# Sample rows of the output projection and the down projection: two column blocks at once, on columns 0-63 and 64-127 of the array

## The diff under test

The sample tile takes two column blocks in one unit. Its matmuls alternate: block n goes to partitions 0-63 of a PSUM bank and block n + 1 to partitions 64-127 of the same bank, that is to columns 0-63 and columns 64-127 of the array. The stationary operand is the same 128 x 64 block for both, loaded once for each. A step then has 32 + 2 = 34 units. In the output projection the sample units stand behind the eighth tile of blocks 0 and 2; in a down step they are the last two units. VectorE adds the two halves of such a unit with two instructions.

```diff
-N_DN = 36 * (NFG - 1)
-DN_WIDE = 108
+N_DN = 34 * (NFG - 1)
+DN_WIDE = 102
 LN1_READY = {0: 2, 2: 5, 4: 8}
-LN1_T_WO = {4: 0, 6: 1, 8: 2}
+LN1_T_WO = {4: 0, 6: 1, 7: 2}
 LN1_T_GU = {0: [3], 1: [4, 5], 2: [6], 3: [7, 8]}
 RES_REGION = [2, 1, 7, 3, 4, 5, 6, 0]
 RES_ORDER = [0, 1, 2, 3, 4, 5, 6, 8, 7]
-WO_ADDS = [0, 1, 2, 3, 4, 5, 6, 8, 9, 10, 11, 12, 13, 7] + list(range(14, 36))
+WO_UNITS = [(0, t) for t in range(9)] + [(1, t) for t in range(8)] + [(2, t) for t in range(9)] + [(3, t) for t in range(8)]
+N_WO = len(WO_UNITS)
+WO_LAST = N_WO - 8
+WO_ADDS = [0, 1, 2, 3, 4, 5, 6, 8, 9, 10, 11, 12, 13, 7] + list(range(14, N_WO))
 WO_K = [0, 1, 2, 3, 4, 5, 6, 8, 9, 10, 11, 12, 13, 14, 7, 15]
...
 def dn_first(g):
-    return 36 * g if g < NFG - 1 else 36 * (NFG - 2)
+    return 34 * g if g < NFG - 1 else 34 * (NFG - 2)
 
 
 def dn_tile(x, last):
 
-    return (x % 4, x // 4) if last else (x // 9, x % 9)
+    if x >= 32:
+        return 2 * (x - 32), 8
+    return (x % 4, x // 4) if last else (x // 8, x % 8)
+
+
+def columns(n, t):
+
+    return [n, n + 1] if t == 8 else [n]
 
 
 def wo_bank(m):
-    return m % 8 if m < 27 else m % 4
+    return m % 8 if m < WO_LAST else (m - WO_LAST) % 4
+
+
+def wo_before(m):
+
+    return max(x for x in range(m) if wo_bank(x) == wo_bank(m))
+
+
+def wo_done(n):
+
+    return max(m for m, (first, t) in enumerate(WO_UNITS) if n in columns(first, t))
...
 def dn_bank(m):
-    return 4 + m % 2 if m < DN_WIDE else 4 + m % 4
+    return 4 + m % 2 if m < DN_WIDE else 4 + (m - DN_WIDE) % 4
...
-            for n in range(4):
-                for t, (c0, R) in enumerate(OWN_TILES):
-                    m = 9 * n + t
-                    if m == 0:
-                        e.wait_ge(b_y.sem, b_y.at[(7, 0)])
-                    elif m == 4:
-                        e.wait_ge(a_lg.sem, a_lg.at[(7, 2)])
-                    elif m == 5:
-                        e.wait_ge(a_out.sem, a_out.at[(7, 2)])
-                    if m >= 27:
-                        e.wait_ge(wo_ad.sem, wo_ad.at[m - 4 if m >= 31 else 26])
-                    elif m >= 8:
-                        e.wait_ge(wo_ad.sem, wo_ad.at[m - 8])
-                    for k in WO_K:
-                        if t == 0 and k % 8 == 0:
-                            w_wait(e, U_WO + 2 * n + k // 8)
-                        if k == 7 and m in (0, 4):
-                            e.wait_ge(a_out.sem, a_out.at[(7, m // 4)])
-                        elif k == 15 and m == 0:
-                            e.wait_ge(b_y.sem, b_y.at[(7, 2)])
-                        ins = e.matmul(ps[:R, wo_bank(m), :], lhsT=aT[:, k, c0:c0 + R], rhs=unit_view(U_WO + 2 * n + k // 8)[:, k % 8, :],
+            for m, (n, t) in enumerate(WO_UNITS):
+                c0, R = OWN_TILES[t]
+                if m == 0:
+                    e.wait_ge(b_y.sem, b_y.at[(7, 0)])
+                elif m == 4:
+                    e.wait_ge(a_lg.sem, a_lg.at[(7, 2)])
+                elif m == 5:
+                    e.wait_ge(a_out.sem, a_out.at[(7, 2)])
+                if m >= 8:
+                    e.wait_ge(wo_ad.sem, wo_ad.at[wo_before(m)])
+                for k in WO_K:
+                    if k == 7 and m in (0, 4):
+                        e.wait_ge(a_out.sem, a_out.at[(7, m // 4)])
+                    elif k == 15 and m == 0:
+                        e.wait_ge(b_y.sem, b_y.at[(7, 2)])
+                    for i, col in enumerate(columns(n, t)):
+                        u = U_WO + 2 * col + k // 8
+                        if k % 8 == 0 and ((n, t) in ((0, 0), (2, 0)) or i == 1):
+                            w_wait(e, u)
+                        ins = e.matmul(ps[64 * i:64 * i + R, wo_bank(m), :], lhsT=aT[:, k, c0:c0 + R], rhs=unit_view(u)[:, k % 8, :],
                                        start=(k == 0), stop=(k == 15))
-                    ins.then_inc(wo_fm.sem)
-                    if n == 3 and t in LN1_T_WO:
-                        ln1_T(LN1_T_WO[t])
+                ins.then_inc(wo_fm.sem)
+                if n == 3 and t in LN1_T_WO:
+                    ln1_T(LN1_T_WO[t])
...
-                for x in range(36):
+                for x in range(34):
                     m = dn_first(g) + x
                     n, t = dn_tile(x, last)
                     c0, R = OWN_TILES[t]
...
                     elif m >= 2:
                         e.wait_ge(f_ad.sem, f_ad.at[m - 2])
                     for i, (gg, kc) in enumerate(chunks):
-                        ins = e.matmul(ps[:R, dn_bank(m), :], lhsT=actT[gg % 2][:, kc, c0:c0 + R],
-                                       rhs=unit_view(ud + i // 2)[:, i % 2, 512 * n:512 * (n + 1)],
-                                       start=(i == 0), stop=(i == len(chunks) - 1))
+                        for half, col in enumerate(columns(n, t)):
+                            ins = e.matmul(ps[64 * half:64 * half + R, dn_bank(m), :], lhsT=actT[gg % 2][:, kc, c0:c0 + R],
+                                           rhs=unit_view(ud + i // 2)[:, i % 2, 512 * col:512 * (col + 1)],
+                                           start=(i == 0), stop=(i == len(chunks) - 1))
                     ins.then_inc(f_dn.sem)
...
             def wo_add(m):
-                n, t = m // 9, m % 9
+                n, t = WO_UNITS[m]
                 R = OWN_TILES[t][1]
-                rs = resid[t][:R, 512 * n:512 * (n + 1)]
                 e.wait_ge(wo_fm.sem, wo_fm.at[m])
                 if n == 0:
                     e.wait_ge(r_b.sem, r_b.at[t])
-                tensor(rs, rs, ps[:R, wo_bank(m), :], ALU.add).then_inc(wo_ad.sem)
-
-            def wo_stats(m):
-                n, t = m // 9, m % 9
+                for i, col in enumerate(columns(n, t)):
+                    rs = resid[t][:R, 512 * col:512 * (col + 1)]
+                    ins = tensor(rs, rs, ps[64 * i:64 * i + R, wo_bank(m), :], ALU.add)
+                ins.then_inc(wo_ad.sem)
+
+            def wo_stats(m, cols=None):
+                n, t = WO_UNITS[m]
                 R = OWN_TILES[t][1]
                 e.wait_ge(wo_ad.sem, wo_ad.at[m])
-                return e.bn_stats(out=stn[:R, t, n, :], in_=resid[t][:R, 512 * n:512 * (n + 1)])
+                for col in cols or columns(n, t):
+                    ins = e.bn_stats(out=stn[:R, t, col, :], in_=resid[t][:R, 512 * col:512 * (col + 1)])
+                return ins
...
             def ln1_in(t):
                 R = OWN_TILES[t][1]
-                wo_add(27 + t)
-                wo_stats(27 + t).then_inc(n_bn.sem)
+                if t < 8:
+                    wo_add(WO_LAST + t)
+                    wo_stats(WO_LAST + t).then_inc(n_bn.sem)
+                else:
+                    wo_stats(WO_LAST - 1, [3]).then_inc(n_bn.sem)
...
             def add_down(m, n, t):
                 R = OWN_TILES[t][1]
-                rs = resid[t][:R, 512 * n:512 * (n + 1)]
                 e.wait_ge(f_dn.sem, f_dn.at[m])
-                if m < 36:
+                if m < 34:
                     e.wait_ge(n_bf.sem, n_bf.at[t])
-                    fused(rs, rs, ALPHA, ps[:R, dn_bank(m), :], ALU.mult, ALU.add).then_inc(f_ad.sem)
-                else:
-                    tensor(rs, rs, ps[:R, dn_bank(m), :], ALU.add).then_inc(f_ad.sem)
+                for i, col in enumerate(columns(n, t)):
+                    rs = resid[t][:R, 512 * col:512 * (col + 1)]
+                    part = ps[64 * i:64 * i + R, dn_bank(m), :]
+                    ins = fused(rs, rs, ALPHA, part, ALU.mult, ALU.add) if m < 34 else tensor(rs, rs, part, ALU.add)
+                ins.then_inc(f_ad.sem)
 
             def ln2_stats(m, n, t):
                 R = OWN_TILES[t][1]
                 e.wait_ge(f_ad.sem, f_ad.at[m])
-                return e.bn_stats(out=stt_[t % 4][:R, n, :], in_=resid[t][:R, n * 512:(n + 1) * 512])
+                for col in columns(n, t):
+                    ins = e.bn_stats(out=stt_[t % 4][:R, col, :], in_=resid[t][:R, col * 512:(col + 1) * 512])
+                return ins
...
-                    q, R, m = t % 4, OWN_TILES[t][1], first + 4 * t
-                    add_down(m, 0, t)
-                    for n in range(1, 4):
-                        add_down(m + n, n, t)
-                        ln2_stats(m + n - 1, n - 1, t)
-                    ln2_stats(m + 3, 3, t).then_inc(y_bn.sem)
+                    q, R = t % 4, OWN_TILES[t][1]
+                    units = [(first + x, dn_tile(x, True)[0]) for x in range(34) if dn_tile(x, True)[1] == t]
+                    add_down(*units[0], t)
+                    for i in range(1, len(units)):
+                        add_down(*units[i], t)
+                        ln2_stats(*units[i - 1], t)
+                    ln2_stats(*units[-1], t).then_inc(y_bn.sem)
```

More of the change, by code:

```diff
@@ L449, in build_nc @@
         r_g = sig("r_g", RES_ORDER); r_b = sig("r_b", RES_ORDER)
-        wo_fm = sig("wo_fm", range(36)); wo_ad = sig("wo_ad", WO_ADDS)
+        wo_fm = sig("wo_fm", range(N_WO)); wo_ad = sig("wo_ad", WO_ADDS)
```

(15 more changed lines are left out.)

## What the kernel has to compute

```python
D_MODEL = 2048; BATCH = 4; SEQ = 2048; DEC_BATCH = 128; DEC_SEQ = 4; D_FF = 5632
def _layer(x, S0, buf, ...):
    proj = x @ w_in                                       # 2048 x 7168
    ...                                                   # HGRN2 heads -> o_a, gated conv -> y_b
    mix = jnp.concatenate([o_a, y_b], axis=-1) @ w_o      # 2048 x 2048
    h = _layernorm(ALPHA * x + mix, ln1_g, ln1_b)
    ff = (jax.nn.silu(h @ w_gate) * (h @ w_up)) @ w_down  # 2048 x 5632, 5632 x 2048
    out = _layernorm(ALPHA * h + ff, ln2_g, ln2_b)
    return out, S, new_buf
```

## Baseline

| what | value |
|---|---|
| time, median of 3 runs | 1949.32 us (1948.74 to 1950.2) |
| span of the profiled execution | 2235.8 us (slowest core; 2210.6 to 2235.8 us over the cores) |
| TensorE matmul busy | 2112.1 us, 94% of the span |
| VectorE busy | 932.4 us, 42% |
| mean granted TensorE clock | 0.821 on the slowest core, 0.826 as the median of each die |
| share of the chain that ended last | TensorE 86%, VectorE 6%, issue 4% |

### One profiled run, no edit

One profiled execution on the slowest core, in us unless ns is written; L12 is line 12 of the kernel. 1 busy time (PEld: TensorE's weight loads), 2 busy tenths in 40 slices (PEclk: granted clock), 3 DMA queues, 4 the chain that ended last, 5 costly groups with the idle time before them and its releaser, 6 DMA issues.

```text
span 2235.8 us, 28247 instructions; the slowest of 8 cores (2210.6 to 2235.8 us)
## 1 busy us (share of the span) xinstructions
PE 2112.1 (94%) x10852; PEld 1111.1 (50%) x10913; DVE 932.4 (42%) x1384; ACT 403.6 (18%) x746; POOL 230.9 (10%) x172
## 2 busy tenths in 40 slices
PE   5999878999999999988999999999999999999986
PEld 2444444555555553435535454545454545455642
DVE  5871464334444338472042535250404040404149
ACT  1442444222233310033100000000000000000023
POOL 1001110111111000014300000000000000000015
PEclk9788777888888888877888888888888888889998
DMA  8522863767676488344445574744242434345413
GB/s 166 154 86 21 69 58 34 64 60 65 59 66 59 46 204 161 50 43 65 73 61 112 84 143 76 132 85 76 38 76 38 76 43 71 48 66 76 76 38 141
DMA packets 286123, 176.58 MB, mean 79 GB/s; under 512 B 142875, under 2 KB 275155, under 8 KB 280981
## 3 DMA queue, kind: packets, MB, share of 16 engines
q0 software_dynamic: 245504, 115.35, 42.6%
q1 hardware_dynamic: 40193, 59.01, 8.7%
q10 hardware_dynamic: 296, 0.41, 0.1%
HBM read 272.14 MB, written 17.97 MB: 130 GB/s over the span
## 4 chain that ended last, share of the span: by engine, by line
PE 86%; DVE 6%; issue 4%; DMA 2%; ACT 2%; DVEq 0%; ACTq 0%; POOL 0%; POOLq 0%; SPq 0%
PE ps L699 18%; PE ps L781 17%; PE ps L784 17%; PE ps L820 16%; PE ps L515 6%; PE ps L741 4%; PE ps L682 2%; DVE arC L1157 2%; DVE arC L1149 1%; DVE arC L1192 1%; PE ps L633 1%; DMA arA<-w_up 1%; PE ps L500 1%; ACT arC L833 1%; DMA misc<-ln_b 1%
## 5 line engine op out<-in xcount | busy, mean ns | idle before, releaser
L699 PE MATMUL ps<-arB,slots 128*128 128x363 bf16 (+1 forms) x2304 | 453.8, 363 | 4.4 <-ACT arC L833 4.4
L1149 DVE TENSOR_TENSOR arA<-misc,ps 128x363 bf16<-128x363 f32 x132 | 70.4, 533 | 670.5 <-ACT misc L833 670.5
L699 PEld LDWEIGHTS ps<-arB,slots 128*128 128x128 bf16 x2304 | 246.9, 109 | 183.3 <-issue 22.0
L820 PE MATMUL ps<-slots,arA 128*128 128x512 bf16 (+1 forms) x988 | 275.2, 418 | 1.9 <-DVE arC L1149 0.3
L1149 DVE TENSOR_TENSOR arC<-arC,ps 128x512 f32<-128x512 f32 x320 | 218.6, 686 | 137.8 <-PE ps L820 102.3
L781 PE MATMUL ps<-arB,slots 128*128 128x363 bf16 (+1 forms) x1296 | 252.3, 357 | 10.4 <-ACT arB L833 10.4
L833 ACT ACTIVATE misc<-ps 128x363 f32<-128x363 f32 (+4 forms) x151 | 73.0, 483 | 1044.1 <-PE ps L784 1036.2
L784 PE MATMUL ps<-arB,slots 128*128 128x363 bf16 (+1 forms) x1200 | 232.6, 355 | 0.0
L781 PEld LDWEIGHTS ps<-arB,slots 128*128 128x128 bf16 x1296 | 137.4, 107 | 111.2 <-issue 16.6
L820 PE MATMUL ps<-arA 128*128 128x512 bf16 (+1 forms) x563 | 173.7, 429 | 12.7 <-DMA slots<-w_down 9.2
L820 PEld LDWEIGHTS ps<-slots,arA 128*128 128x128 bf16 (+1 forms) x1008 | 101.9, 106 | 151.6 <-issue 105.7
(11 more groups left out here) (177 smaller groups left out, 1758.6 us busy)
## 6 DMA issues: line engine op xcount, KB each, us to landing
slots<-w_in POOLq DMA_DIRECT2D x55, 512.0 KB, 8.3
arC<-xo SPq DMA_DIRECT2D x16, 1024.0 KB, 8.7
slots<-w_down POOLq DMA_DIRECT2D x14, 1024.0 KB, 9.3
slots<-w_gate POOLq DMA_DIRECT2D x13, 1024.0 KB, 13.4
slots<-w_up POOLq DMA_DIRECT2D x12, 1024.0 KB, 9.4
arA<-w_up POOLq DMA_DIRECT2D x9, 1024.0 KB, 9.4
arC<-xp SPq DMA_DIRECT2D x8, 1024.0 KB, 8.3
arA<-w_gate POOLq DMA_DIRECT2D x8, 1024.0 KB, 14.6
```

The lines of the kernel that those rows point to most:

```text
L699: ins = e.matmul(ps[:, gi, 0:c1 - c0], lhsT=wv[:, k, :], rhs=xnT[:, k, c0:c1], start=(k == 0), stop=(k == KC - 1))
L820: ins = e.matmul(ps[:R, dn_bank(m), :], lhsT=actT[gg % 2][:, kc, c0:c0 + R], rhs=unit_view(ud + i // 2)[:, i % 2, 512 * n:512 * (n + 1)], ...
L1149: return e.tensor_tensor(out=out, in0=in0, in1=in1, op=op)
```

## Measured

Run time went down by 1.3%.

| what | before | after |
|---|---|---|
| time, median of four runs | 1949.76 us (1948.74 to 1951.38) | 1925.71 us (three of the four from 1924.71 to 1926.39, the fourth 2020.62) |
| ratio after / before, 95% interval | | 0.9873 (0.9857 to 0.9890) |
| span of the profiled execution | 2235.8 us, second trace 1950.4 us | 1923.4 us |
| mean granted TensorE clock there | 0.821, second trace 0.972 | 0.971 |

The account below looks back on a forecast made before the run. TensorE was taken to bound the kernel where the change acts. The sum 36.3 - 4.8 - 1 - 3 = 27.5 us traced, scaled to 24 us timed, gave 1925.5 us, range 1917 to 1945.

Parts of the forecast that it names:

- a pair would cost what one matmul costs: Sample matmuls of projection and down steps: both array halves stream at once, so a pair costs one slot of 303 ns.
- 1.13 slots for a pair: Sample matmul pairs: estimate from the skill page's 2.38 times for three column tiles, in place of 1 slot.
- the first term: Sample matmuls of projection and down steps: half of their 72.7 us on TensorE goes, 36.3 us traced.
- The price of a slot: Sample matmuls of projection and down steps: 303 ns each, from 72.7 us of TensorE time in all.
- The scaling itself: Whole kernel: 27.5 us traced, times 1949.3 / 2235.8, is 24 us for the timed runs.
- The weight loads are hidden: Sample units: a 64-column load takes 116 ns, and two fit under one matmul of 303 ns.
- The loss of 3 us behind the projection: First layernorm behind the output projection: 3 us traced of the saving come back as waiting.
- The wait named: Behind the projection: the first layernorm already makes TensorE wait 10.4 us for ScalarE.
- The last down step brought nothing: Last down step: VectorE is the limit, so halving its 32 sample matmuls (9.7 us, half 4.8) gives nothing.
- the two more instructions behind the last unit: End of the last down step: two more VectorE instructions, 0.57 us each, cost about 1 us traced.
- The rival, that the halves take turns: Sample units: half of 240 weight loads no longer hide, adding 12 us timed: 1961 us; chance of slower 0.10.

## Looking back

### Why the prediction was right, and which of its steps were not

**The main cause: two matmuls with 64 stationary columns, on the two halves of the array, share one slot.** The prediction said that a pair would cost what one matmul costs. It does: with alternating halves a pair starts every 0.215 us at a granted clock of 1.00, and single matmuls on one half take the same from start to start (16 of them 3.57 us, with 0.12 us for the change of shape). 16 sample matmuls at the end of a down step took 1.85 us on both halves and 3.57 us when they stood in the same place but all on columns 0-63. That is 15.5 us in nine down steps. With the regrouping alone, the sample units of a down step together at its end but all on columns 0-63, the kernel took 1945.6 us, against 1949.03 before; with the pairs in the down steps alone, the projection as before, 1931.1 us, against 1950.89. The whole change gave 24.05 us, 19.8 of them in the down steps. The Trainium skill ("TensorE: Matmul & The Clock Gate", Part 3, section "Measured speedup vs the span model") gives 2.38 times for three column tiles, from which 1.13 slots for a pair were estimated. This trace shows 1.0 for its two tiles of 64 columns, and the measurement decides.

**Forecast 1925.5 us, measured 1925.71 us. The sum is closer than its terms.** The prediction let TensorE save 36.3 us traced at the low clock, 31.7 us scaled to the timed runs, and took back 5.1 us in the last down step and 2.6 us behind the projection, both scaled, which leaves 24.0. On the mean of the eight cores, in two traces at equal clock, TensorE saved 7.3 us in the projection and 23.6 us in the down steps, 30.9 us in all; 3.8 us went at the end and 2.5 us behind the projection, and the span is 24.7 us shorter. Two errors inside the first term, the next two points, cancelled by luck.

**The price of a slot was too high.** The prediction halved 303 ns a matmul, a busy time read at a granted clock of 0.82, and scaled the sum with the ratio of the times, to 264 ns a matmul. What a pair saves is one slot, 0.2155 us at full clock. For 120 pairs that is 25.9 us, where 31.7 us were booked. The clock isn't the whole reason: at a granted clock of 0.97 the busy time is still 271 ns (47.7 us for the 176 sample matmuls of the down steps), since it follows each matmul to its end, 381 ns after its start, while the next one has begun. The scaling itself came near, as TensorE bounds nearly all of this kernel; where VectorE sets the pace it need not.

**The weight loads are hidden within a unit, but each visit to the sample rows has a price.** The prediction took all loads as hidden and gave the change of shape no cost. A unit of four sample matmuls took 0.98 us where four slots are 0.86 us: each visit to the sample rows costs 0.12 us more. Whether that is a weight load or the change of shape itself isn't shown. The change makes one visit a step in place of four. That gain was never a term of the prediction, and it came in unseen with the high price of a slot. The kernel with the sample units only regrouped measured it: 3.4 us (1.9 to 5.7 by its interval). The slots and 27 visits fewer add up to 25.9 + 3.2 = 29.1 us; the other 1.8 of the 30.9 us are not accounted for.

**The loss of 3 us behind the projection came, but not on the slowest core traced.** The prediction said that the first layernorm would give 3 us of the projection's saving back. On the mean core 2.5 us went: from the projection's last matmul to the first down matmul it took 121.9 us before and 124.5 us after. The wait named was not the one that grew: on the slowest core the waits for ScalarE fell from 12.8 to 10.0 us, on core 0 from 9.6 to 9.2, and the layernorm's transposes came to wait 9.8 us for VectorE. On that core of the kernel before, a wait of 7.2 us for the transfer of w_up already filled the stretch; it went away, and the first down step began 7.8 us earlier with 7.4 us saved in the projection. On five of the eight cores w_up cost at most 2.1 us before, and there the stretch grew from about 120 to about 124.5 us. The timed runs agree with a loss: the whole change gave 24.05 us and the down steps alone 19.8, which leaves about 4 us for a projection in which TensorE saves 7.3. The interval of the kernel with the pairs in the projection alone (0.9917 to 0.9999) is too wide to say more.

**The last down step brought nothing, as said.** VectorE is busy 14.58 of 15 us there in the changed kernel. With the last down step alone put back to single units, TensorE finished 3.4 us later, and the stretch behind its last matmul was 3.8 us shorter. The stretch from the first down matmul to the end was 950.0 us against 950.4 us with the pairs (949.7 and 949.9 us on the mean of the cores). The forecast loss was 5.1 us scaled, 4.2 of saving and 0.9 of tail; 3.4 and at most 0.4 us were measured. The saving was priced with the high slot, and the two more instructions behind the last unit cost less than said.

**The rival, that the halves take turns, is out.** With turns a step's 16 sample matmuls would have taken the 3.57 us that they take on one half; they took 1.85 us, and the kernel is faster, not slower.

### What to carry to other kernels

Where a stationary operand has 64 columns, as here, give two of its outputs the two halves of the array and issue them close together: a pair cost one slot here, and it counts only where TensorE sets the pace. Put such odd-shaped units together, as each visit to them costs 0.12 us here. Take the price of a matmul from start to start, not from its busy time, and check the granted clock of the trace first. And before a loss behind a stage is called absent, look at all cores: on the slowest one another wait may have stood in the same place.

### What the runs showed of the hardware that was not expected

In this trace TensorE did not keep the program's order of starts between matmuls on different column halves. This was in a kernel like the changed one, but with all matmuls of one half ahead of all of the other half in a unit. With sixteen matmuls on one half in front of sixteen on the other, the first of the second half started at 816.98 us, ahead of three earlier ones of the first half (817.19, 817.40, 817.62 us). With four in front of four, all overlapped (1.88 us for 16 matmuls against 1.85 us alternating), and that kernel took 1927.88 us. With sixteen, four overlapped and the unit took 6.19 us in place of 3.58; 32 slots of 0.2155 us without any overlap would be 6.9 us. The Trainium skill ("TensorE: Matmul & The Clock Gate", Part 3, section "The mechanism") states that matmuls are strictly in program order in start and end. The starts in this trace differ from that for matmuls on different column halves, and the measurement decides; of the ends the profile has modelled values alone, so the runs do not show their order.

The first sample unit of the projection ran below full clock. Behind a wait of 6.2 us for VectorE its 32 matmuls took 5.93 us in the changed kernel, at a mean granted clock of 0.60 (the window below), against 3.58 us for the second unit at 1.00. From 742 to 746 us the granted clock was 0.50, the level of 1.2 GHz, and from 748 us on 1.00, that of 2.4 GHz. The kernel before has the same, behind a wait of 5.3 us: 0.69 over its first sample unit, 16 matmuls in 5.00 us, against 3.57 us for the next such unit.

```profile
743.18:749.11 5.93, 5.93 (x32) 4.04 (x33) 5.83 (x4) 0.00 (x0) 0.00 (x0) 0.60 1.16 163
```
